# First key pages, first states and the query block fetched and stored in attention's last head; early plain buffers laid into the experts' ring

## What was changed

It does four things.

- The ring is split in two: `ring` (the upper projections of the four expert places) is allocated first, and the plain buffers of stages 1 and 2 become views of it; `down_ring` (the lower projections) is allocated with stage 3 and holds the transposed keys `KT` and, in stage 4, the weights `wst`. The places of values, keys and states in `ring` are computed by `decode_places`; the views are laid so that what is still in use in the last attention head lies where the values go.
- SP, in the last attention head, stores `early_q` to `qd`, loads the key groups 0 to 2 and the states of head 0, and then stores the last `mix_rows` as before. In stage 3 the same steps fall away, and the order of the rest is: queries, key group 3, v of unit 1, values.
- POOL copies `early_q` to `qbd` and `early_k` to `kS` after its set-up; SP's values and TensorE's last scores of unit 0 wait for both (`q_moved`).
- VectorE's order in unit 0: key transposes 0 to 2, queries, scan, levels 1 to 3, key transpose 3, levels 4 to 6, masks.
- In stage 4 SP issues the upper weights of two experts before its wait for the split weights and the two lower ones behind it.

```diff
+KEY_RING, VALUE_RING = 3, 4
+KEYS_AT = VALUE_RING * PG * 512
...
-            m.qbd = middle.enter_context(nc.sbuf_tensor("qbd", [128, DB, HEADS, 32], F32))
-            m.kS = middle.enter_context(nc.sbuf_tensor("kS", [128, HEADS, NS], F32))
+            m.ring = middle.enter_context(nc.sbuf_tensor("ring", [128, RING * UP], F32))
+            m.values, m.keys, m.states, m.new_states = decode_places(m)
...
+                m.mixA = view(HEADS, TOK)
+                m.early_q, m.early_k = view(DB, HEADS, 32), view(HEADS, NS)
+                m.vs = view(TILES, 256)
+                m.halves, m.causal = view(128), view(128)
+                assert begun[0] == KEYS_AT
+                m.sq, m.sk, m.work = view(TOK), view(TOK), view(2 * TOK + TILES * 128)
+                m.aw, m.qT = view(KD, 128), view(TOK)
+                m.few = view(RING * UP - begun[0])
...
-            m.ring = sb("ring", [128, RING * (UP + DOWN)])
+            m.qbd = sb("qbd", [128, DB, HEADS, 32])
+            m.kS = sb("kS", [128, HEADS, NS])
+            m.down_ring = sb("down_ring", [128, RING * DOWN])
...
             head(HEADS - 1, True)
             sp.wait_ge(stored, 32 * HEADS + 1)
+            sp.wait_ge(q_ready, HEADS)
+            sp.wait_ge(k_ready, HEADS)
+            sp.wait_ge(saved, HEADS * 3 + 1)
+            sp.dma_start(m.qd.rearrange("n p m -> p n m"), m.early_q[:, :, :, :].rearrange("p n h t -> p n (h t)")).then_inc(m.qd_out, 16)
+            sp.wait_ge(m.pages_in, 16)
+            sp.wait_ge(w_ready, HEADS * NZ + 1)
+            for g in range(KEY_RING):
+                load_keys(sp, a, m, g, page_numbers(nc, a, m, g))
+            sp.wait_ge(scored, HEADS * 16)
+            load_states(sp, a, m, 0)
             sp.wait_ge(head_done, HEADS + 1)
...
-            sp.wait_ge(m.pages_in, 16)
...
             def load_values(g):
-                pages = pages_of.pop(g)
+                pages = pages_of.pop(g) if g in pages_of else page_numbers(nc, a, m, g)
...
-            for g in range(KR):
-                load_keys(g)
-            sp.dma_start(qd.rearrange("n p m -> p n m"), m.qbd[:, :, :, :].rearrange("p n h t -> p n (h t)")).then_inc(qd_out, 16)
-            load_keys(KR)
             sp.wait_ge(qd_out, 16)
             load_queries(0)
+            next_key_group(KR)
             load_v(sp, 1)
-            load_states(sp, 0)
             sp.wait_ge(m.mix_stored, (HEADS - 1) * 16)
             sp.wait_ge(m.last_mix_stored, 16)
+            sp.wait_ge(q_moved, 2)
             for g in range(VR):
                 load_values(g)
...
+            pool.tensor_copy(m.qbd[:, :, :, :], m.early_q[:, :, :, :]).then_inc(q_moved, 1)
+            pool.tensor_copy(m.kS[:, :, :], m.early_k[:, :, :]).then_inc(q_moved, 1)
...
                 if n:
                     pe.wait_ge(o_ready, n)
+                else:
+                    pe.wait_ge(q_moved, 2)
...
-            masks()
+            for g in range(KR):
+                keys(0, g)
             queries(0)
             dve.wait_ge(pool_step, 9)
             cumulate(0)
             with_keys(0)
             for lv in range(1, LEVELS):
                 subs(0, lv)
-                if lv > 2:
-                    keys(0, lv - 3)
+                if lv == 3:
+                    keys(0, KR)
+            masks()
...
-            load_expert(sp, a, m, 0)
+            for n in range(2):
+                load_up(sp, a, m, n)
             sp.wait_ge(w_split, KD)
-            load_expert(sp, a, m, 1)
+            for n in range(2):
+                load_down(sp, a, m, n)
```

More of the change, by code:

```diff
@@ L217, in load_down, with decode_places, page_numbers, load_keys @@
     e, r = n % NG * EG + n // NG, n % RING
-    down = m.ring[:, RING * UP + r * DOWN:RING * UP + r * DOWN + DOWN].rearrange("p (f n) -> p f n", f=FC)
+    down = m.down_ring[:, r * DOWN:r * DOWN + DOWN].rearrange("p (f n) -> p f n", f=FC)
     wd_d = a.w_down[0, :, :, :].rearrange("e (k p) n -> e p k n", p=128)
     sp.dma_start(down, wd_d[e, :, :, :]).then_inc(m.expert_in[r], 16)
+def decode_places(m):
+    ends = [0]
+    for n in (KEYS_AT, KEY_RING * PG * 512, DB * 128, DB * 128):
+        ends.append(ends[-1] + n)
+    V, K, Ss, Sn = (m.ring[:, ends[i]:ends[i + 1]] for i in range(4))
+    V = V.rearrange("p (r j e) -> p r j e", r=VALUE_RING, j=PG)
+    K = K.rearrange("p (r j e) -> p r j e", r=KEY_RING, j=PG)
+    Ss, Sn = (x.rearrange("p (b v) -> p b v", b=DB) for x in (Ss, Sn))
+    return V, K, Ss, Sn
+def page_numbers(nc, a, m, g):
+    _, pages = nc.values_load_multi_w_load_instructions(
+        m.pages[0:1, g * PG:g * PG + PG], engines=[mybir.EngineType.SP], min_val=0,
+        max_val=a.cache_k.shape[1] - 1)
+    return pages
+def load_keys(sp, a, m, g, pages):
+    kc = a.cache_k[0, :, :, :, :].rearrange("n p h e -> n p (h e)")
+    for j, page in enumerate(pages):
+        sp.dma_start(m.keys[:, g % KEY_RING, j, :], kc[page, :, :]).then_inc(m.k_in[g % KEY_RING], 16)
+def load_states(sp, a, m, h):
+    sp.dma_start(m.states[:, :, :], a.state_hgrn[0, :, h, :, :].rearrange("b k v -> k b v")).then_inc(m.s_in, 16)
 def column(v, n):
@@ L337, in _ @@
             step(pool.memset(m.coef[:, 0:1], 1.0))
-            step(pool.memset(m.qbd[:, :, :, :], 0.0))
+            step(pool.memset(m.early_q[:, :, :, :], 0.0))
             step.wait()
@@ L569, in attention_phase @@
         sq, sk, w = m.sq, m.sk, m.aw
-        rq, rk, qT, kT = (sb(f"a_{n}", [128, TOK]) for n in ("rq", "rk", "qT", "kT"))
+        rq, rk, qT, kT = m.work[:, 0:TOK], m.work[:, TOK:2 * TOK], m.qT, sb("a_kT", [128, TOK])
         vs_flat = m.vs[:, :, :].rearrange("p t e -> p (t e)")
@@ L656, in keep_head @@
                 for mm in range(2):
-                    o = m.qbd[64 * mm:64 * mm + 64, :, h, 8 * mm:8 * mm + 8]
+                    o = m.early_q[64 * mm:64 * mm + 64, :, h, 8 * mm:8 * mm + 8]
                     i = qT[64 * mm:64 * mm + 64, SEQ:TOK].rearrange("p (b t) -> p b t", b=DB)
@@ L972, in heads_and_decode_phase @@
         sb, sem = scope(nc, ctx)
-        ends = [0]
-        for n in (16 * PAGES * 32, KR * PG * 512, DB * 128, DB * 128, VR * PG * 512):
-            ends.append(ends[-1] + n)
-        KT, K, Ss, Sn, V = (m.ring[:, ends[i]:ends[i + 1]] for i in range(5))
-        KT = KT.rearrange("p (c n k) -> p c n k", c=16, n=PAGES)
-        K = K.rearrange("p (r j e) -> p r j e", r=KR, j=PG)
-        Ss, Sn = (x.rearrange("p (b v) -> p b v", b=DB) for x in (Ss, Sn))
-        V = V.rearrange("p (r j e) -> p r j e", r=VR, j=PG)
+        V, K, Ss, Sn = m.values, m.keys, m.states, m.new_states
+        KT = m.down_ring[:, :].rearrange("p (c n k) -> p c n k", c=16, n=PAGES)
         z = {n: sb(f"h_z{n}", [128, WS]) for n in "fqg"}
@@ L1032, in heads_and_decode_phase @@
         q4_in = [sem("d_q4_in0"), sem("d_q4_in1")]
-        k_in = [sem(f"d_k_in{n}") for n in range(KR)]
+        k_in = m.k_in
         dv_in = [sem(f"d_v_in{n}") for n in range(VR)]
```

80 lines of the change are left out of this document (35 added, 45 removed).

## The computation

```
xn = rms(x);  z = xn @ w_in               # 7 parts of 512 columns: q, k, v | hq, hf, hi, hg
o_da = differential attention, 4 heads of 2 x 64 (prompt: causal over 1024 keys;
       samples: softmax over 2048 paged keys of cache_k[page_table] and 8 new ones,
       values from cache_v[page_table])
o_hg = HGRN2: a gated linear recurrence with a 128 x 128 state per head, chunked;
       the samples start from state_hgrn
h = x + [o_da | o_hg] @ w_out
y = h + MoE(rms(h))                       # top 1 of 4 groups, then top 2 of 4 experts in it
```

## Where the time went without the edit

| | us |
|---|---|
| median of 3 runs | 1319.72 |
| lowest, highest | 1317.49, 1323.42 |
| the profiled execution | 1331.89 |
| its span | 1330.3 |
| its stage 3 | 541.8 to about 836.7 |

### One profiled run, no edit

The page is one execution under the profiler, slowest core; times in us unless marked ns, Lnnn a source line. Parts: engine busy times, 40 slices in busy tenths (PEclk is TensorE's granted clock), DMA queues, the critical chain, the costliest instruction groups (busy, mean ns, idle before and its releaser), DMA issues. The chain is left out here.

```text
span 1330.3 us, 24213 instructions
## 1 busy us (share of the span) xinstructions
PE 1130.9 (85%) x9100; PEld 843.3 (63%) x9100; DVE 576.8 (43%) x1023; ACT 468.3 (35%) x884; POOL 302.2 (23%) x320
## 2 busy tenths in 40 slices
PE   6989999799999999267878688799928999998885
PEld 6989999577787878145656465588714444443342
DVE  5412021454545554688787875512172222223221
ACT  8011100454545444466767673423210111111111
POOL 4300000000000000322322321623001333335543
PEclk9989999699998999678787878899958999999998
DMA  7320310302122030799998978563426689784211
GB/s 202 98 64 15 98 34 4 94 34 99 48 70 76 17 114 18 233 338 338 297 339 279 330 263 298 172 226 125 156 77 252 212 280 278 253 298 101 56 26 22
DMA packets 138288, 210.56 MB, mean 158 GB/s; under 512 B 24173, under 2 KB 81070, under 8 KB 134082
## 3 DMA queue, kind: packets, MB, share of 16 engines
q1 hardware_dynamic: 118306, 171.88, 38.6%
q0 software_dynamic: 17856, 33.21, 9.5%
q10 hardware_dynamic: 2016, 3.93, 0.8%
HBM read 179.68 MB, written 60.82 MB: 181 GB/s over the span
## 5 line engine op out<-in xcount | busy, mean ns | idle before, releaser
L2427 PE MATMUL ps<-ring,e_xgT 128*128 x400 | 183.0, 612 | 14.6 <-issue 14.6
L2427 PEld LDWEIGHTS ps<-ring,e_xgT 128*128 128x128 f32 x400 | 76.4, 196 | 105.8 <-issue 105.8
L700 PE MATMUL ps<-xh,a_wh 128*128 128x384 f32 (+1 forms) x288 | 100.9, 350 | 6.2 <-ACT a_ro L858 3.4
L700 PE MATMUL ps<-xl,a_wh 128*128 128x384 f32 (+1 forms) x288 | 96.9, 337 | 0.0
L700 PE MATMUL ps<-xh,a_wl 128*128 128x384 f32 (+1 forms) x288 | 96.7, 336 | 0.0
L2459 PE MATMUL ps<-ring,e_hT 128*128 x200 | 90.2, 594 | 3.5 <-ACT e_hT L2502 1.8
L2497 ACT ACTIVATE e_sg<-ps 128x256 f32<-128x256 f32 x32 | 12.2, 381 | 224.9 <-PE ps L2427 224.9
L2384 POOL DMA_INDIRECT out_y_prompt<-e_oE,slot_to x32 | 50.5, 1577 | 155.9 <-issue 125.8
L1263 POOL TENSOR_TENSOR h_X<-h_X,h_q 128x256 f32<-128x256 f32 (+1 forms) x56 | 44.8, 813 | 178.3 <-ACT h_X L1531 125.4
L2533 DVE TENSOR_TENSOR e_hid<-e_sg,ps 128x256 f32<-128x256 f32 x32 | 13.4, 419 | 162.1 <-ACT e_sg L2497 162.1
L398 PE MATMUL ps<-p_wvh,xh 128*128 128x256 f32 (+1 forms) x288 | 81.4, 283 | 0.4 <-POOL xl L352 0.4
(11 more groups left out here) (390 smaller groups left out, 2499.6 us busy)
## 6 DMA issues: line engine op xcount, KB each, us to landing
ring<-in_cache_k SPq DMA_DIRECT2D x128, 256.0 KB, 4.2
ring<-in_cache_v SPq DMA_DIRECT2D x128, 256.0 KB, 5.5
ring<-in_w_gate SPq DMA_DIRECT2D x16, 1024.0 KB, 6.3
ring<-in_w_up SPq DMA_DIRECT2D x16, 1024.0 KB, 10.2
ring<-in_w_down SPq DMA_DIRECT2D x16, 1024.0 KB, 9.6
zT<-a_zs POOLq DMA_DIRECT2D x12, 544.0 KB, 3.0
aw<-in_w_in SPq DMA_DIRECT2D x12, 512.0 KB, 3.8
p_wv<-in_w_in SPq DMA_DIRECT2D x8, 512.0 KB
```

The costliest lines, as they stand in the source:

```text
L700: ins = pe.matmul(m.ps[:, 7, 0:w0], left[:, n, k, :], right[:, k, c0:c0 + w0], start=(k == 0 and j == 0), stop=(k == KD - 1 and j == 2))
L2427: ins = pe.matmul(m.ps[:, 2 + u, :], xgT[:, u, k, :], up_k[:, bass.ds(r, 1), :, k, :].squeeze(1), start=(k == 0), stop=(k == KD - 1))
```

## Forecast, written ahead of the run

The prediction took a line between VectorE and ScalarE in stage 3's unit 0, then VectorE's wait for unit 1's keys, to set the pace; -4.4 - 2.4 = -6.8 us gave 1312.9 us, range 1307.5 to 1318.

## Measured

New time over old: 0.9951, so close to no change.

| | before | after |
|---|---|---|
| median, 20 runs each | 1323.99 us | 1319.43 us |
| lowest, highest | 1317.49, 1332.67 | 1310.24, 1325.92 |
| span of the profiled execution | 1330.3 | 1318.8 |
| stage 3 in it (start to stage 4) | 295.17 | 288.43 |

The ratio is 0.9951, 95% interval 0.9931 to 0.9970: -6.5 us of 1323.99, with 4.0 to 9.1 in the interval. (The two medians alone are 4.6 us apart, the means 6.1.) Two later sets of 12 runs of the same kernel gave 0.9943 (0.9915 to 0.9972) and 0.9951 (0.9926 to 0.9975). The forecast was -6.8 us. Its absolute 1312.9 us starts from a median of three runs, 1319.72, and 20 runs of the same kernel gave 1323.99; so the measured 1319.43 lies above the range (1307.5 to 1318.0), while the change of the time, -6.5 us, is close to the one forecast.

A forecast was written before the change was run, and what follows sets the result against it.

The forecast's parts named there:

- Start: Stage 3, unit 0: three transposes end at 548.6, query product at 549.3, hidden under the scan's wait for ScalarE; cost 0.
- Term 1: Unit 0 on VectorE: level 6 ends at 562.4 and ScalarE's table load of unit 1 moves to 563.6; -4.4 us.
- Masks: Unit 0 on VectorE: behind level 6, done by 567.7 at the latest, hidden under ScalarE's gates; 0, otherwise a 2 us loss.
- Term 2: Unit 1's keys: SP issues them 13.7 us earlier, so VectorE's wait for them goes; -2.4 us.
- rival A: Unit 1's keys are late again because DMA carries the values first; only -4.4 us comes, 1315.3 us; chance 0.11.
- The sum: Whole kernel: -4.4 - 2.4 = -6.8 us, giving 1312.9 us from a median of 1319.7.
- the prediction's own sign: Stage 3's start to unit 1's first transpose: if not 6.8 us shorter, a term is wrong.
- POOL's copies: POOL after its set-up, early_q to qbd and early_k to kS: 1.5 us for both, cost 0.
- rival C: Unit 0: transposes and POOL's set-up exclude each other, +3.2 us, so -3.6 us, 1316.1 us; chance 0.05.
- The last head: Last attention head: SP's added store, key and state loads finish with 17 us to spare; cost 0, at worst 1.9 us.
- Rival D: Last attention head: key pages hold up the zT store of 515.89; slower, +7, 1327 us; chance 0.05.
- Rival B: Whole stage 3: DMA is the true bound, bytes leaving the stage give 11.9 us, 1307.9 us; chance 0.08.

The follow-up runs named there:

- queries_late: Changed kernel with SP's four query loads behind key group 3 instead of ahead of it; a single run, 1306.53 us.
- order_only: Kernel before with only VectorE's order changed (three key transposes first, masks last), keys still fetched at the stage's start; ratio 1.0016 to the kernel before.
- prefetch_only: Changed kernel with VectorE's order of before (masks first, key transposes behind levels 3 to 6), prefetch kept; ratio 1.0000 to the kernel before.
- values_first: Changed kernel with VectorE's order of before and SP issuing the values ahead of key group 3; ratio 0.9991 to the kernel before.
- views_only: Changed kernel's buffer places and POOL copies, but first keys, query-block store and states issued in stage 3 and VectorE's order of before; ratio 0.9997 to kernel before.

## Review

### Why the prediction held, and where its steps did not

- **Start.** Three transposes end at +6.73 and the query product at +7.30, as forecast (548.6 and 549.3 are +6.8 and +7.5). The step that failed is "The scan waits for ScalarE until 549.68 anyway, so this costs nothing": ScalarE itself came 1.1 us later. The query loads now stand right behind v in SP's queue, and queries_late, one profile, puts 0.6 to 1.0 us on that. The prediction listed the new order of the queue and priced only its issue times, not what it does to the transfers already under way.
- **Term 1, -4.4 us.** The transposes left the line as worked out, but level 6 was done at +22.35 instead of +20.6 (562.4): 1.1 us from the start, and 0.54 from the last subtraction, which took 0.95 us instead of 0.41 beside a product of POOL (560.42, 1.73 us for two). Measured together: -2.75 us at ScalarE's table load. The mechanism held; the term was mis-sized by 1.7 us.
- **Masks.** Forecast 0, done by 567.7 (+25.9): they ended at 566.20, +27.0, and the scan of unit 1 still waited 0.40 us for ScalarE. The price of 0 held. Ahead of the query product they would have delayed the scan by 1.6 to 2.0 us and unit 1's first transpose by only 0.2 to 0.6 (+41.43 against +40.88 to 41.25), since POOL's products then caught fewer subtractions. The prediction had not seen this.
- **Term 2, -2.4 us.** No wait for keys at unit 1; the keys went out at +22.4, where +21.7 was worked out, and stood ready. VectorE came for them at +40.96, where it had come at +43.8 (585.6) before: 2.9 us from the first term and 2.4 from this one. But the sum was put as two terms that add, and rival A as "Only term 1 comes". Unit 1's first transpose starts at the later of two times, VectorE's and the pages', and the pages' time hangs on VectorE's own first transpose through the ring of three. The halves alone show it: order_only, with the pages fetched late, comes at +50.46, and prefetch_only, with late transposes and group 3 ahead of the values, at +47.57, both later than before. Rival A is refuted by the changed kernel, which has no wait for keys; what the early transposes are worth with pages as late as before's, no run shows.
- **The sum.** At unit 1's first transpose -5.3 us (+46.27 to +40.96, and +41.25, +40.88 in the repeats) and not -6.8: by the prediction's own sign a term was wrong. That the whole still shows -6.5 us is within its interval of 4.0 to 9.1, which holds 5.3 as well, so that -6.5 lies so close to -6.8 is in part luck. The stage's length, 288.43, 288.65 and 286.54 us in the three profiles against 295.17, shows 6.5 to 8.6 less; but a single execution's length proves little: values_first, at a ratio of 0.9991, has 286.8 us, and prefetch_only, at 1.0000, has 290.6. From unit 6's to unit 7's first transpose before takes 39.2 us and so does the first profile after, and the second profile after takes 34.5. Whether later units add to the 5.3 us is left open.
- **POOL's copies.** 1.03 and 0.39 us, 1.42 in all against 1.5, over at +5.6, no one waiting. POOL's set-up was over at +4.3, as before: rival C did not come, as the duration of the transposes beside POOL had said.
- **The last head.** Twelve keys from 498.43, the states at 515.67; ScalarE's copy into the zT buffer waited for TensorE alone (520.79, 0.91 us), as before. Rival D had no place. Rival B's -11.9 us lies outside the interval. The DMA engines' 0.78 in the second stretch and the ratios of prefetch_only and values_first (1.0000 and 0.9991, though the same bytes had left the stage) speak against it too.
- **The views.** 0, by views_only. In stages 4 and 5 the first profile took 491.2 us from stage 4's start against 493.4, and views_only 491.4: the order of the expert weights shows nothing beyond the spread (order_only, with the order of before, took 492.0).

### What to carry to other kernels

Where a queue fills a small ring, ask which instruction frees the place that the next load needs: here the prefetch brought nothing while that consumer stayed late, and the earlier consumer nothing while the loads stayed late. Add two gains only when they lie on one chain; where they meet in a wait, take the later of the two arrivals. And when loads are moved forward in a queue, price what they do to the urgent loads just ahead of them.

### What the runs showed of the hardware that I had not expected

A key transpose of 128x2048 takes 2.30 us with POOL idle and beside all of POOL's work that fell on one, while a 128x256 subtraction in the same line goes from 0.41 to 2.19 us beside POOL's products. So a line of VectorE with the same instructions took 11.94 us instead of 13.34 in the three versions in which POOL's products started 1.5 us earlier against it. And ScalarE waited 3.0 to 3.8 us in all for the three loads of 256 KB at the stage's start where the four query loads followed them from about +1.5 us, and 1.9 to 2.4 us where keys did from +3.0 to +3.2.
